# A new order of stages within a head of a gated linear recurrence layer

**Trace summary.** How to read it: one execution, slowest core, us unless ns; L and a number is a source line. 1 busy time by engine, 2 the same in 40 slices (tenths; PEclk the granted TensorE clock), 3 DMA queues, 4 the chain that set the end, 5 groups by cost and what they waited for, 6 DMA issues and landing times.

```text
span 3377.5 us, 49658 instructions; the slowest of 8 cores (3335.0 to 3377.5 us)
## 1 busy us (share of the span) xinstructions
PE 2760.1 (82%) x14275; PEld 1273.0 (38%) x14538; DVE 2121.6 (63%) x3537; ACT 1429.5 (42%) x3228; POOL 681.2 (20%) x656
## 2 busy tenths in 40 slices
PE   5777889987788889976777878989877777889895
PEld 2333434433333434432333333444333333434442
DVE  4556575676555566677656657576765657475766
ACT  3444455234544464254343424721434343256223
POOL 1222210011222210053323222000222232210011
PEclk8889999998888999987788889999988889999998
DMA  4332435441331525537565452353335654533431
GB/s 99 54 54 35 66 63 80 71 69 27 54 54 23 102 33 93 97 73 164 138 134 134 113 136 62 71 96 63 61 81 130 135 127 114 129 69 67 86 70 51
DMA packets 88534, 285.21 MB, mean 84 GB/s; under 512 B 9168, under 2 KB 15312, under 8 KB 69840
## 3 DMA queue, kind: packets, MB, share of 16 engines
q0 software_dynamic: 28672, 176.21, 31.0%
q1 hardware_dynamic: 59600, 105.82, 10.7%
HBM read 409.62 MB, written 48.56 MB: 136 GB/s over the span
## 4 chain that ended last, share of the span: by engine, by line
PE 43%; DVE 18%; issue 16%; DMA 12%; ACT 8%; POOL 1%; DVEq 1%; SPq 1%; ACTq 0%; another core or an unknown queue 0%; POOLq 0%
PE pR L850 11%; PE pR L775 9%; DMA ss_out<-ssm 5%; PE pR L839 5%; PE pR L670 5%; DVE hn L1172 5%; DMA Sf<-sp_out 4%; PE pR L642 4%; PE pR L801 3%; ACT og L1056 2%; DVE C L1350 2%; DVE ssm L1306 2%; ACT Sf L1037 1%; DMA SQ<-lnraw 1%; DVE vh L1247 1%
## 5 line engine op out<-in xcount | busy, mean ns | idle before, releaser
L670 PE MATMUL pR<-w,hn 128*128 128x512 bf16 (+1 forms) x2114 | 599.7, 434 | 30.3 <-ACT szh L1002 9.3
L775 PE MATMUL pR<-gT,w 128*128 128x512 bf16 x1988 | 470.6, 390 | 11.3 <-ACT gT L1072 3.2
L850 PE MATMUL pR<-hn,w 128*128 128x512 bf16 x1992 | 460.7, 383 | 23.0 <-DVE C L1437 20.4
L670 PEld LDWEIGHTS pR<-w,hn 128*128 128x128 bf16 (+1 forms) x2176 | 227.0, 109 | 306.3 <-issue 151.3
L642 PE MATMUL pR<-hn,w 128*128 128x512 bf16 x985 | 286.0, 429 | 53.4 <-DVE ssm L1306 21.2
L924 ACT ACTIVATE SQ<-hT 128x512 f32<-128x512 f32 (+1 forms) x272 | 167.7, 630 | 354.6 <-DVE hT L1332 196.7
L775 PEld LDWEIGHTS pR<-gT,w 128*128 128x128 bf16 x2048 | 200.5, 100 | 248.8 <-issue 37.5
L850 PEld LDWEIGHTS pR<-hn,w 128*128 128x128 bf16 x2048 | 196.8, 99 | 246.4 <-issue 31.8
L801 PE MATMUL pR<-hn,w 128*128 128x512 bf16 x1006 | 260.7, 400 | 15.1 <-DVE hn L1172 5.4
L1002 ACT ACTIVATE szh<-pR 128x256 bf16<-128x256 f32 x256 | 96.8, 380 | 392.7 <-DVE vh L1247 392.7
L1332 DVE TENSOR_TENSOR hT<-hT,pR 128x512 f32<-128x512 f32 x256 | 172.1, 682 | 139.7 <-PE pR L775 137.3
(11 more groups left out here) (190 smaller groups left out, 4265.7 us busy)
## 6 DMA issues: line engine op xcount, KB each, us to landing
w<-WAVZ POOLq DMA_DIRECT2D x32, 1024.0 KB, 10.5
w<-WO POOLq DMA_DIRECT2D x32, 1024.0 KB, 10.8
w<-WBUZ POOLq DMA_DIRECT2D x32, 1024.0 KB, 10.2
ssm<-st_in SPq DMA_DIRECT2D x128, 256.0 KB, 3.2
ss_out<-ssm SPq DMA_DIRECT2D x128, 256.0 KB, 3.2
w<-WAQF POOLq DMA_DIRECT2D x32, 512.0 KB, 7.1
w<-WG POOLq DMA_DIRECT2D x16, 1024.0 KB, 10.2
w<-WBV POOLq DMA_DIRECT2D x16, 1024.0 KB, 11.0
```

The source lines that it names most:

```text
L670: ins = mm(pp[0:M, :], lhsT=hn[:, kt, lt * 128:lt * 128 + M], rhs=w[:, kt, :], start=(kt == 0), stop=(kt == 7))
L775: ins = mm(pp[:, :], lhsT=w[:, a, (m % 4) * 128:(m % 4 + 1) * 128], rhs=gT[:, 8 * g + a, 512 * b:512 * b + 512], start=(a == 0), stop=(a = ...
L850: ins = mm(pp[:, :], lhsT=w[:, kt, off:off + 128], rhs=hn[:, kt, 512 * b:512 * b + 512], start=(kt == 0), stop=(kt == 7))
```

**Starting point.**

| | before |
|---|---|
| time, median of 3 (range) | 3374.52 us (3366.16 to 3503.45) |
| the profiled execution: time, span | 3378.95 us, 3377.5 us |
| busy: PE, DVE, ACT, POOL | 82%, 63%, 42%, 20% |
| PE busy and granted clock, 80 to 400 us (layer 0, p = 0) | 253.4 of 320 us, 0.89 |
| the same, 1590 to 2030 us (layer 0, p = 1) | 330.9 of 440 us, 0.85 |
| the same, 2480 to 2930 us (layer 2, p = 1) | 338.7 of 450 us, 0.87 |
| chain that ended last: DMA ss_out<-ssm, DMA Sf<-sp_out | 5%, 4% of the span |
| PE waits at 2480 to 2950 us: L744 <- DVE qk; L703 <- DVE Sx; L753 <- DVE ssm | 21.6; 18.0; 17.7 us |
| loads of Sf: number, median from issue to landing | 16, 11.7 us |

**Reference program.**

```python
def hgrn2_mixer(h, s0, w_in, lb, g_norm, w_out):
    proj = h @ w_in
    q, f, i, z = jnp.split(proj, [D_MODEL, 2 * D_MODEL, 2 * D_MODEL + D_INNER], axis=-1)
    ...
    o, S = hgrn2_chunkwise(q, k, v, logf, s0)
    o = rmsnorm(o, g_norm).reshape(B, L, D_INNER).astype(h.dtype)
    return (o * jax.nn.silu(z)) @ w_out, S

    def step(S, inp):                       # one chunk of tokens
        qb, kb, vb, gb = inp
        b = jnp.cumsum(gb, axis=1)
        o_inter = jnp.einsum('bthk,bhkv->bthv', qb * jnp.exp(b), S)
        ...
        o = o_inter + jnp.einsum('btsh,bshv->bthv', att, vb)
        b_last = b[:, -1]
        k_dec = kb * jnp.exp(b_last[:, None] - b)
        S = jnp.exp(b_last)[..., None] * S + jnp.einsum('bshk,bshv->bhkv', k_dec, vb)
        return S, o
```

**Modification.** The stages of a head stand in another order, and the load of the next head's state, until now part of the stage q2 on SyncE, is a stage of its own (sfl), put after the second state product of the head before. The second key transposition and second scores come earlier, the next head's scans and reciprocals (qa[2], qa[3], qb[2], qb[3]) behind the state products, and sprep behind the next head's fourth value product. No instruction is added or removed.

```diff
@@ the first head
         yield "stl", c0[0:2]
+        yield "sfl", c0
         yield "sbl", c0
@@ each head
-        seq += [("ktr", c + (0,))] + v[4] + [("att", c + (0,)), ("ktr", c + (1,))]
-        if p == 1 and h > 0:
+        tail = p == 1 and h > 0
+        seq += [("ktr", c + (0,))] + v[4] + [("att", c + (0,))]
+        if tail:
             seq += [("sfin", (i, p, h - 1)), ("tls", (i, p, h - 1))]
         if h > 0:
             seq += [("tp", (i, p, h - 1, 1))]
-        seq += qa[0] + [("ra", c + (0,))] + v[5] + qa[1] + su[0] + [("ra", c + (1,))] + qa[2]
-        if p == 1 and h > 0:
+        seq += v[5] + [("ktr", c + (1,)), ("ra", c + (0,)), ("att", c + (1,))] + qa[0] + v[6] + [("ra", c + (1,))] + su[0]
+        if p == 1 and not last:
+            seq += [("sfl", n)]
+        if tail:
             seq += [("tps", (i, p, h - 1))]
-        seq += v[6] + [("rb", c + (0,))] + su[1] + qa[3] + [("att", c + (1,))] + qb[0] + su[2] + [("ra", c + (2,))]
-        seq += so + v[7]
+        seq += [("rb", c + (0,))] + v[7]
         if last:
             seq += [("w", (("wo", i, p, 1, 1), 1))]
         elif h < 6:
             seq += [("w", (("wv", i, p, h + 2), h % 2))]
-        seq += [("rb", c + (1,)), ("tl", c + (0,))] + qa[4] + su[3] + qb[1] + [("ra", c + (3,))] + qb[2]
+        seq += su[1] + qa[1] + [("ra", c + (2,)), ("rb", c + (1,)), ("tl", c + (0,))] + su[2] + qb[0] + so + su[3] + qb[1]
+        seq += [("ra", c + (3,))] + su[4] + qa[2] + [("rb", c + (2,)), ("tp", c + (0,))] + su[5] + nv[0] + su[6] + [("rb", c + (3,)), ("tl", c + (1,))]
+        seq += qa[3] + nv[1] + su[7]
+        if p == 1 and not last:
+            seq += [("sbl", n), ("q2", n), ("vz", n + (8,))]
+        seq += qa[4] + qb[2] + nv[2] + qb[3]
         if h >= 4 and not last:
             seq += out(1)
-        seq += su[4] + nv[0] + [("rb", c + (2,))] + qb[3] + su[5] + [("tp", c + (0,))] + nv[1] + su[6] + [("rb", c + (3,)), ("tl", c + (1,))]
-        seq += nv[2] + su[7] + qb[4]
+        seq += nv[3]
         if p == 1 and not last:
-            seq += [("sbl", n), ("q2", n), ("vz", n + (8,)), ("sprep", n)]
-        seq += nv[3]
+            seq += [("sprep", n)]
+        seq += qb[4]
         yield from seq
@@ SyncE
-            def q2(i, p, h):
+            def sfl(i, p, h):
```

More of the change, by code:

```diff
@@ L1712, in program_sp @@
             nc.sync.dma_start(out=csb[:], in_=cst[:, :]).then_inc(d_c, 16)
-            run(dict(x=x, xs=xs, ys=ys, nhn=nhn, stl=stl, q2=q2, ra=ra, su=su, bld=bld, bstat=bstat, cv=cv, final=final))
+            run(dict(x=x, xs=xs, ys=ys, nhn=nhn, stl=stl, sfl=sfl, ra=ra, su=su, bld=bld, bstat=bstat, cv=cv, final=final))
         program_pe()
```

**Estimate beforehand.** In the second group's recurrent layers, the order in which TensorE and VectorE hand work to each other was taken as the bound. Minus 25, 30 and 15, plus 20, saved about 50 us: 3325 us, range 3265 to 3385.

**Outcome.** Slower: a run takes 0.86% more time than it did.

| | before | after |
|---|---|---|
| time, median (range of the runs) | 3374.09 us (3366.16 to 3503.45) | 3401.24 us (3399.05 to 3585.29) |
| ratio after / before | | 1.0086, 95% interval 1.0063 to 1.0109 |
| median span of the cores of each die | 3362.9, 3356.6 us | 3385.0, 3379.1 us |
| busy PE, DVE | 82%, 63% | 82%, 62% |

The change makes the kernel about 27 us slower.

A forecast was written before the change was run, and what follows sets the result against it.

The forecast's parts named there:

- For the first group the change gives and takes about equally: First token group's recurrent heads: gains and losses of the new order were taken to cancel, with no us in the sum.
- The late load of the state: Second group: next head's state loaded only after the last sample store; loading it earlier saves 25 of 32 us.
- The sample key product behind the second reciprocal: Second group: this product waits behind VectorE's queue with the next head's second reciprocal; most goes, minus 30 us.
- The sample updates: Second group: waits for sample updates, 19.0 us a layer, shrink without a reciprocal among most; minus 15 us over both layers.
- The crowded tail: Head's end: both scans and reciprocals crowd where TensorE has little work; 0.7 us for each of 28 heads, plus 20 us.
- the way to the other side: Strongest counter-case: VectorE's crowded tail stalls TensorE 3 us in each of 28 heads, plus 84 against 70 saved: 3390 us.

**Why the prediction was wrong.**

It forecast 3325 us, from two waits that would go and one that would shrink, against a small cost at the end of a head. Measured were 3401.24 us against 3374.09 us, slower by 0.86% (interval 0.63% to 1.09%), outside its range of 3265 to 3385 us.

**The main cause.** The new order gathered the decay work of the next head (scans, reciprocals, scalings of keys and queries) behind the state products: in one head of the first pass VectorE then works for 13.5 us with no gap of more than 0.2 us. With TensorE's order left wholly as in the change, and only this work moved back between the state products, the kernel took 3315.9 us in place of 3401.24 us, and the seven measured heads of the four passes 80.4 us less. In the first group the block delays the casts of the value products, behind them ScalarE's gate and its copy of the transposed keys, and so the transposition of the outputs: 24.1 us of TensorE's waits in a pass, 5.3 us before (core 0). In the second group the same move takes away what stood between the sample updates, so that they catch up with the store and load of their three buffers: VectorE idles 97.4 us for loads, 14.8 us before (core 0). With a fourth buffer and the decay work left where the change has it, this group's seven heads took 17.0 and 22.2 us less; what the shortage takes from TensorE was seen in its waits only in part (90.0 and 85.5 us in the layer 0 pass).

**"For the first group the change gives and takes about equally": wrong, by more than the kernel lost.** It was put at nothing, with no sum behind it. The first group's two passes became 34.8 us longer, where the whole kernel lost 27. With the old order back for the first group alone, the ratio to the kernel before was 0.9994 (0.9966 to 1.0021).

**The late load of the state, 25 us: right mechanism, wrong size.** The wait went away with the change. With the load alone moved ahead in the old order, the second group's seven heads gained 3.5 and 7.9 us, 11.4 us in all, the kernel took 3359.97 us, and the ratio was 0.9978 (0.9946 to 1.0011). The forecast had read 13.7 and 18.0 us from core 0, the slowest of that execution; there the heads did gain 14.0 and 19.4 us, but in the median of the cores it is much less.

**The sample key product behind the second reciprocal, 30 us: the wait went, the time did not.** It fell from 44.5 us in the kernel to 2.3 us (core 0). But VectorE still had the same queue to do, and the next product to need it waited instead: the value product behind the late sample updates and the first reciprocal, 39.7 us in the layer 0 pass of the second group, 1.6 us before. The whole new order gave the second group's seven heads 10.4 us, no more than the early load alone.

**The sample updates, 15 us: wrong sign.** The wait that the step named, of the update's own product, went (36.7 us in the kernel before, 0.7 us after, core 0), but all of TensorE's waits that ended with a sample update rose, in the layer 0 pass from 30.8 to 53.4 us. The step asked only for VectorE's queue, and not whether a buffer would be back in time; the fourth buffer shows that it was not.

**The crowded tail, 0.7 us in each of 28 heads, 20 us in all: too small.** It was named, and the way to the other side (3 us in 28 heads, 3390 us) was near what came. With the decay work moved back between the state products the gain was 80.4 us over 28 intervals between heads, 2.9 us each. Against the kernel before, the heads of that kernel took 46.8 us less in the second group, where 70 us had been taken off, and 16.6 us less in the first, where nothing had: that the sum without the crowding comes near the forecast saving is in part luck. The term was too small because the block was held against TensorE's work alone. The chain through the cast, ScalarE's gate and its key copy was not followed; there TensorE stood still for 2.31 and 3.83 us in one head.

**Is it the length of the reciprocals?** Only in the second group. With the reciprocals replaced by copies (0.43 in place of 3.35 us) the new order took 3239.0 us and the old one 3259.9 us, and the new order's gain in the second group was 28.7 and 17.1 us. The first group stayed 14.5 and 10.2 us slower in the new order. There it is where the block stands and what it meets: with the transposition of the last outputs put behind the second scores, four stages later, and nothing else moved in this group, its seven heads took 293.3 and 290.9 us in place of 308.7 and 306.8 us. Which part of the block does it beside the reciprocals is not shown.

What the spread decay work and a fourth buffer give in one kernel stays open. The last heads of the passes, which prepare no next one, became 2.0 to 4.3 us longer; with the fourth buffer those of the second group took 6.0 and 3.9 us less again, and for the first group it stays open.

**What to carry to other kernels.**

Where a long piece of work of an in-order engine is moved off one wait, list everything that will stand behind it in that engine's queue, and follow each one step further, through the engine that waits for it, down to TensorE. Spread such work between the products rather than gather it: the same stages at other places of the list were worth 85 us here, and the gaps they leave between updates also hide the transfers of the updates' buffers. When an order serves two uses (here a group with samples and one without), sum up each by itself.

**What the runs showed of the hardware.**

- A wait of TensorE can cost more than it lasts. Behind a wait of 3.83 us the granted clock was 0.50, which is 1.2 GHz, for 5.5 us, and eight products took 3.62 instead of 1.89 us. Not every wait did this: the products behind the wait of 2.31 us in the same head ran at 1.00. With the shorter waits of the kernel whose output transposition stands later, the clock of the first pass was 0.92 against 0.88, and the same work kept TensorE busy for 4.8 us less. The Trainium skill, in "TensorE: Matmul & The Clock Gate", section "HAM oscillation — how this bites in real kernels", describes matmuls that start cold after each wait between groups; for the wait of 3.83 us this trace agrees, with the 0.50 above.
- A reciprocal of 128x512 f32 took 3.35 us on VectorE, a copy of that shape 0.43 us, a scan 1.22 us. The Trainium skill, in "VectorE: DVE Perf Modes", section "First, the fixed hardware budget", says that the reciprocal is an iterative divide with repeats; the factor of 7.8 between these two rows goes with that, though no run here shows the repeats themselves.
- The sample transfers of 256 KB that the chain of the second group names after one another took 3.4 to 7.3 us each, where their median over the kernel before was 3.2 us: back to back, they set the pace of the sample updates in that stretch.
